# The modulation product of a two-block transformer kernel, made on VectorE between the heads of the first block

## What was changed

The 12 products are made while the heads of the first block run, one for each head and four more. VectorE alone makes each: one multiplication by a per-partition scalar and seven multiply-adds. GpSimd only issues the loads of `w_ada`, into two areas that are free until the gates. TensorE's four matmuls of a block stand ahead of the head's last product. ScalarE and GpSimd make nothing of the modulation, and nothing of it is left in the feed-forward loop or the down projection.

```diff
 def order1():
     return weave(len(GR1), (SB_AT, 3, HEADS, {"sbA": 0, "sbB": 2, "sbC": 3}),
+                 (SB_AT - 1, 3, ADAS, {"ada": 0}),
                  (SB_AT + 3 * HEADS + 1, 3, HEADS, {"dfA": 0, "dfB": 2, "dfC": 3, "dfD": 4}),
...
-    adac = area(lent, 5120, 2, 512)
+    adaw = [area(W, 16768, KT, 512), area(lent, 8192, KT, 512)]
+    adac = area(W, 20864, 2, 512)
...
+        pool.wait_ge(S["gemm1"], 2)
         for j in range(ADAS):
-            w, out = slot(2 + j % 2), adac[:, j % 2, :]
-            pool.wait_ge(S["ada_scaled"], j + 1)
-            pool.wait_ge(S["ada_mm"], j + 1)
-            for k in range(1, ADA_SCALED):
-                if k > 1:
-                    pool.wait_ge(S["ada_step"], j * (ADA_SCALED - 1) + k - 1)
-                nc.gpsimd.tensor_tensor(out, out if k > 1 else w[:, 0, :], w[:, k, :], ALU.add).then_inc(S["ada_step"], 1)
+            if j >= 2:
+                pool.wait_ge(S["ada_sum"], j - 1)
+            pool.dma_start(adaw[j % 2], w_ada[:, 512 * j:512 * j + 512].rearrange("(k p) n -> p k n", p=P)).then_inc(ina[j % 2], 16)
...
             elif kind == "gate":
+                act.wait_ge(S["ada_sum"], ADAS)
...
-        def scale(b, n):
-
-            act.wait_ge(ina[b], n)
-            for k in range(ADA_SCALED):
-                v = slot(2 + b)[:, k, :]
-                last = act.activation(v, v, ACT.Copy, scale=csil[:, k:k + 1])
-            last.then_inc(S["ada_scaled"], 1)
...
+        def modulation(j):
+
+            b, w = j % 2, adaw[j % 2]
+            if j >= 2:
+                dve.wait_ge(S["ada_mm"], j - 1)
+            dve.wait_ge(S["csil"], 1)
+            dve.wait_ge(ina[b], 16 * (j // 2 + 1))
+            st.do(ts(adac[:, b, :], w[:, 0, :], csil[:, 0:1], None, ALU.mult))
+            for k in range(1, KT - 1):
+                st.wait()
+                st.do(stt(adac[:, b, :], w[:, k, :], csil[:, k:k + 1], adac[:, b, :], ALU.mult, ALU.add))
+            st.wait()
+            stt(adac[:, b, :], w[:, KT - 1, :], csil[:, KT - 1:KT], adac[:, b, :], ALU.mult, ALU.add).then_inc(S["ada_sum"], 1)
...
-        def modulation(j, b):
-
-            dve.wait_ge(S["ada_step"], j * (ADA_SCALED - 1) + (ADA_SCALED - 1))
-            for k in range(ADA_SCALED, KT):
-                if k > ADA_SCALED:
-                    dve.wait_ge(S["ada_more"], j * (KT - 1 - ADA_SCALED) + (k - ADA_SCALED))
-                stt(adac[:, b, :], slot(2 + b)[:, k, :], csil[:, k:k + 1], adac[:, b, :], ALU.mult, ALU.add)\
-                    .then_inc(S["ada_more" if k < KT - 1 else "ada_sum"], 1)
...
                 if i == 1 and before:
-                    modulation(j - 1, 1 - b)
                     mlp(j * 2 - 1, 1)
...
+        def ada_mm(j):
+            pe.wait_ge(S["ada_sum"], j + 1)
+            for n in range(4):
+                at = T + 4 * j + n
+                last = mm(pb[7][:, at:at + 1], adac[:, j % 2, P * n:P * n + P], ones[:, 0:1], start=True, stop=True)
+            last.then_inc(S["ada_mm"], 1)
...
             if s == "sbC":
...
+                ada_mm(h)
...
             if s == "dfC":
...
+                if HEADS + h < ADAS:
+                    ada_mm(HEADS + h)
...
         with pe.Fori(0, UPS // 2) as i:
             for b in range(2):
                 up(i * 4 + (2 + 2 * b), i * 8 + (4 + 4 * b))
-                ada_mm(i * 2 + b, b)
-        pe.wait_ge(S["mod_done"], 1)
         for kk in range(FT):
...
-            if kk in (3, 7):
-                ada_mm(ADAS - 2 + kk // 4, kk // 4, 0)
```

More of the change, by code:

```diff
@@ L28 @@
 SLOTS = 4
+ADAS = 12
 DIL = ((128, 1), (512, 4), (2048, 16))
@@ L393, in program @@
         "df_s", "row_max", "row_exp", "df_w", "df_tr", "df_wt", "df_o", "df_sq", "df_ms", "df_rs", "df_out",
-        "x_hi", "x_lo", "w_hi", "w_lo", "up", "up_free", "up_sig", "up_step", "ada_scaled", "ada_step", "ada_more", "ada_sum", "ada_mm", "down", "down_out", "mod_done", "toep_mm", "toep_sum",
+        "x_hi", "x_lo", "w_hi", "w_lo", "up", "up_free", "up_sig", "up_step", "ada_sum", "ada_mm", "down", "down_out", "toep_mm", "toep_sum",
         "rot_mm", "rot_out", "rt_s", "rt_p", "rt_y", "rt_ys", "rt_m", "rt_yc", "rt_sq", "rt_v", "rt_r", "rt_out",
@@ L459, in program @@
     ends1 = [max(g for g, x in enumerate(GR1) if x[0] == p) + 1 for p in range(len(PIECES1))]
-    UPS, ADAS = FF // T, 12
+    UPS = FF // T
     DOWNS = [4, 4, 4, 4, 4, 2]
-    ADA_SCALED = 6
     MLP_GROUPS = 4 * UPS + FT
@@ L528, in up @@
             sp.dma_start(slot(4 + b)[:, :, T:512], src[1]).then_inc(inu[b], 16)
-        def ada(j, b):
-            sp.dma_start(slot(2 + b), w_ada[:, bass.ds(j * 512, 512)].rearrange("(k p) n -> p k n", p=P))\
-              .then_inc(ina[b], 16)
         for b in range(2):
@@ L536, in _ @@
             up(b, b)
-            ada(b, b)
         with sp.Fori(1, UPS // 2) as i:
@@ L541, in _ @@
                 up(i * 2 + b, b)
-                sp.wait_ge(S["ada_sum"], i * 2 + (b - 1))
-                ada(i * 2 + b, b)
         sp.wait_ge(S["w_lo"], 4 * (UPS - 2))
         up(UPS - 1, 0)
-        sp.wait_ge(S["ada_sum"], ADAS - 3)
-        ada(ADAS - 2, 0)
         for j, k in enumerate(DOWNS):
-            if j == 1:
-                sp.wait_ge(S["ada_sum"], ADAS - 2)
-                ada(ADAS - 1, 1)
             sp.wait_ge(S["w_lo"], 4 * (UPS - 1 + j))
@@ L644, in _ @@
             pool.dma_start(lamv[:, n, :], a[name].partition_broadcast(P)).then_inc(S["lam_in"], 16)
+        pool.wait_ge(S["gemm1"], 2)
         for j in range(ADAS):
-            w, out = slot(2 + j % 2), adac[:, j % 2, :]
-            pool.wait_ge(S["ada_scaled"], j + 1)
-            pool.wait_ge(S["ada_mm"], j + 1)
-            for k in range(1, ADA_SCALED):
-                if k > 1:
-                    pool.wait_ge(S["ada_step"], j * (ADA_SCALED - 1) + k - 1)
-                nc.gpsimd.tensor_tensor(out, out if k > 1 else w[:, 0, :], w[:, k, :], ALU.add).then_inc(S["ada_step"], 1)
+            if j >= 2:
+                pool.wait_ge(S["ada_sum"], j - 1)
+            pool.dma_start(adaw[j % 2], w_ada[:, 512 * j:512 * j + 512].rearrange("(k p) n -> p k n", p=P)).then_inc(ina[j % 2], 16)
         pool.wait_ge(S["up_free"], FT + 2)
         pool.wait_ge(S["up_step"], 3 * FT)
-        pool.wait_ge(S["ada_mm"], ADAS + 2)
         pool.wait_ge(S["norm_x"], 16)
@@ L847, in sig, with up @@
             act.activation(fe[:, q, :], pb[2 * q][:, 0:T], ACT.Sigmoid).then_inc(S["up_sig"], 1)
-        def scale(b, n):
-            act.wait_ge(ina[b], n)
-            for k in range(ADA_SCALED):
-                v = slot(2 + b)[:, k, :]
-                last = act.activation(v, v, ACT.Copy, scale=csil[:, k:k + 1])
-            last.then_inc(S["ada_scaled"], 1)
-        def up(j, b, n, ada_n, before):
+        def up(j, b, n, before):
             act.wait_ge(inu[b], n)
@@ L861, in up @@
                     high(j * 4 + i, i, up_group(b, i))
-                if i == 1:
-                    scale(b, ada_n)
                 if i == 0 and before:
@@ L867, in up @@
                     sig(j * 2, 0)
-        act.wait_ge(S["csil"], 1)
-        up(0, 0, 32, 16, False)
+        up(0, 0, 32, False)
         with act.Fori(0, UPS // 2) as i:
-            up(i * 2 + 1, 1, i * 32 + 32, i * 16 + 16, True)
-            up(i * 2 + 2, 0, i * 32 + 64, i * 16 + 32, True)
+            up(i * 2 + 1, 1, i * 32 + 32, True)
+            up(i * 2 + 2, 0, i * 32 + 64, True)
         for kk in range(FT):
@@ L880, in _ @@
                 sig(FT - 1, 1)
-            if kk == 1:
-                scale(1, 16 * (ADAS // 2))
         def high2(n):
@@ L889, in high2 @@
                 act.wait_ge(in2[n // 2 % 4], 16 * (n // 8 + 1 + 3))
-            if n < 4:
-                act.wait_ge(S["ada_sum"], ADAS)
-            else:
+            if n >= 4:
                 unit_used(act, n - 4)
@@ L1107, in _, with modulated @@
         tt(csil, sml[:, 8:16], vrows("c"), ALU.mult).then_inc(S["csil"], 1)
+        def modulation(j):
[10 more added lines that the diff above has]
+            stt(adac[:, b, :], w[:, KT - 1, :], csil[:, KT - 1:KT], adac[:, b, :], ALU.mult, ALU.add).then_inc(S["ada_sum"], 1)
+        def modulated():
+            dve.wait_ge(S["ada_mm"], ADAS)
+            st.do(tt(modT[:, :], pb[7][:, T:T + 48], vrows("b_ada", 48), ALU.add))
+            st.wait()
+            st.do(stt(gsa, modT[:, 8:16], 1.0, vrows("g_mix"), ALU.add, ALU.mult))
+            st.do(stt(gsf, modT[:, 32:40], 1.0, vrows("g_ffn"), ALU.add, ALU.mult))
         def keep1(g):
@@ L1179, in df_step @@
                 dve.wait_ge(S["df_rs"], h + 1)
+                if h == ADAS - HEADS - 1:
+                    modulated()
                 stt(dqT[:, h, :], pb[7][:, 0:T], gsub, ors, ALU.mult, ALU.mult).then_inc(S["df_out"], 1)
@@ L1209, in _ @@
                 part1(s, h if s != "mL" else KT - 1)
+            elif s == "ada":
+                modulation(h)
             elif s[0:2] == "sb":
@@ L1265, in _ @@
             up(i * 2 + 2, 0, True)
```

(3 more changed lines are left out.)

## The computation

```python
def first_block(x, meta, ...):
    xn = rmsnorm(h, norm_mix_g)
    sb_q, sb_k, sb_v, df_q, df_k, df_v = split(xn @ w_in)
    o_sb = stick_breaking heads (8);  o_df = differential heads (8)
    gates = sigmoid(xn @ w_gate + b_gate)
    h = h + (gates[0] * (o_sb @ w_br_sb) + gates[1] * (o_df @ w_br_df)) @ w_out
    hn = rmsnorm(h, norm_ffn_g)
    h = h + (silu(hn @ w_ffn_gate) * (hn @ w_ffn_up)) @ w_ffn_down
    return rmsnorm(h, norm_final_g)

def second_block(x, c, ...):
    mod = silu(c) @ w_ada + b_ada
    sh_a, sc_a, gt_a, sh_f, sc_f, gt_f = split(mod, 6)
    h = rms_norm(x, g_mix) * (1 + sc_a) + sh_a
    ...
    x = x + gt_a * (merged @ w_o)
    h = rms_norm(x, g_ffn) * (1 + sc_f) + sh_f
    x = x + gt_f * moe(h, ...)
    return rms_norm(x, g_final)
```

## Where the time went without the edit

| | |
|---|---|
| median of 3 runs | 2003.88 us (2002.84 to 2004.74) |
| profiled execution: time, span | 2004.4 us, 2002.6 us |
| PE busy | 1905.1 us, 95% |
| PEld busy | 1259.8 us, 63% |
| DVE busy | 693.0 us, 35% |
| ACT busy | 597.5 us, 30% |
| POOL busy | 115.7 us, 6% |

### Profiler output for the unedited kernel

How to read it: one execution, slowest core, us unless ns; L and a number is a source line. 1 busy time by engine, 2 the same in 40 slices (tenths; PEclk the granted TensorE clock), 3 DMA queues, 4 the chain that set the end, 5 groups by cost and what they waited for, 6 DMA issues and landing times.

```text
span 2002.6 us, 27425 instructions
## 1 busy us (share of the span) xinstructions
PE 1905.1 (95%) x11143; PEld 1259.8 (63%) x11144; DVE 693.0 (35%) x1163; ACT 597.5 (30%) x987; POOL 115.7 (6%) x94
## 2 busy tenths in 40 slices
PE   7999989989989899999989999999999999999996
PEld 6666668979989799989854444444444444444443
DVE  1111223769974554555521221221221122122122
ACT  2344457466644446546410000010010100001002
POOL 1000000036540000000000000000000000000000
PEclk9999999999999899999969999999999999999998
DMA  5322323579965464434757999999999999999982
GB/s 165 126 85 84 126 84 116 180 257 323 305 232 182 134 206 160 158 117 167 278 213 323 424 428 428 428 429 427 428 429 428 428 428 429 428 429 427 428 375 107
DMA packets 141072, 568.25 MB, mean 284 GB/s; under 512 B 5520, under 2 KB 77304, under 8 KB 116272
## 3 DMA queue, kind: packets, MB, share of 16 engines
q1 hardware_dynamic: 139600, 561.97, 70.9%
q0 software_dynamic: 1408, 5.38, 0.9%
HBM read 566.26 MB, written 3.43 MB: 284 GB/s over the span
## 4 chain that ended last, share of the span: by engine, by line
PE 85%; DVE 6%; ACT 4%; issue 3%; DVEq 0%; DMA 0%; ACTq 0%; SPq 0%
PE banks L1982 23%; PE banks L2017 11%; PE banks L1630 11%; PE banks L1992 6%; PE banks L1640 6%; PE banks L1642 6%; PE banks L1641 6%; PE banks L1972 3%; PE banks L2031 3%; DVE r_wl L1219 2%; PE banks L1575 1%; PE banks L1759 1%; PE banks L1760 1%; PE banks L1761 1%; ACT s_W L1024 1%
## 5 line engine op out<-in xcount | busy, mean ns | idle before, releaser
L1982 PE MATMUL banks<-s_ring,s_W 128*64 128x512 f32 x2048 | 463.2, 600 | 6.3 <-ACT s_W L1024 6.3
L1982 PEld LDWEIGHTS banks<-s_ring,s_W 128*64 128x64 f32 x2048 | 145.8, 138 | 280.7 <-issue 279.8
L1485 DVE TENSOR_TENSOR s_W<-banks,s_W 128x512 f32<-128x512 f32 x128 | 82.1, 683 | 596.8 <-PE banks L1972 596.8
L2017 PE MATMUL banks<-s_ring,s_W 128*64 128x512 f32 x1024 | 226.8, 595 | 0.4 <-ACT s_W L1028 0.4
L1630 PE MATMUL banks<-s_W,s_ring 128*128 128x256 f32 (+1 forms) x768 | 180.0, 391 | 4.6 <-DVE s_W L1076 4.6
L2017 PEld LDWEIGHTS banks<-s_ring,s_W 128*64 128x64 f32 x1024 | 76.2, 138 | 145.0 <-issue 144.3
L1630 PEld LDWEIGHTS banks<-s_W,s_ring 128*128 128x128 f32 x768 | 146.1, 193 | 33.6 <-issue 10.5
L1288 DVE TENSOR_TENSOR r_w2l<-s_ring,r_w2h 128x1024 fp32r<-128x1024 f32 x96 | 116.9, 1223 | 86.5 <-ACT r_w2h L895 86.2
L1033 ACT ACTIVATE s_W<-banks 128x512 f32<-128x512 f32 x32 | 19.1, 597 | 424.7 <-PE banks L2017 424.7
L1640 PE MATMUL banks<-r_x2h,r_w2h 128*128 128x256 f32 x448 | 131.2, 293 | 6.1 <-DVE r_x2l L1302 6.1
L1992 PEld LDWEIGHTS banks<-s_W 128*128 128x128 f32 x1024 | 123.2, 200 | 13.5 <-issue 11.4
(11 more groups left out here) (375 smaller groups left out, 2896.3 us busy)
## 6 DMA issues: line engine op xcount, KB each, us to landing
s_ring<-in_w_mlp SPq DMA_DIRECT2D x192, 2048.0 KB, 15.6
s_ring<-in_w_in SPq DMA_DIRECT2D x38, 1024.0 KB, 5.1
s_ring<-in_w_in SPq DMA_DIRECT2D x12, 2048.0 KB, 8.1
s_ring<-in_w_ada SPq DMA_DIRECT2D x12, 2048.0 KB, 8.3
s_ring<-in_w_ffn_gate SPq DMA_DIRECT2D x11, 1024.0 KB, 5.4
s_ring<-in_w_ffn_up SPq DMA_DIRECT2D x11, 1024.0 KB, 8.0
s_ring<-in_w_ffn_down SPq DMA_DIRECT2D x5, 2048.0 KB, 7.8
s_ring<-in_w_gate SPq DMA_DIRECT2D x4, 2048.0 KB, 8.0
```

What stands on the lines that cost most here:

```text
L1982: last = mm(pb[b][64 * h:64 * h + 64, :], XgT[:, 2 * c + k, :], slot(c, 2)[:, k, 1024 * h + 512 * b:1024 * h + 512 * b + 512], start=c == ...
L2017: last = mm(pb[2][64 * h:64 * h + 64, :], aT[:, k, 64 * c:64 * c + 64], slot(4 + c, 4)[:, k, 512 * h:512 * h + 512], start=c == 0 and k == ...
```

## On the chip

Faster: a run takes 0.98% less time than it did.

The changed kernel takes 1983.57 us (median of 4 runs, 1982.42 to 1986.83) against 2003.36 us for the kernel before in the same comparison: 19.8 us less, ratio 0.9902 with a 95% interval of 0.9887 to 0.9918. The profiled execution after took 1982.42 us with a span of 1980.5 us.

What follows compares the result with a forecast made beforehand. VectorE was taken to bound the feed-forward loop. Gains of 24 us in loop and down projection, less 7 for moved matmuls and 2 for stalls, gave 15 us less, about 1989 us, between 1979 and 1999 us.

Steps and rivals of the forecast that it cites:

- The mechanism: Feed-forward loop: VectorE bounds it; without the modulation its subtraction falls to about 1.22 us and TensorE sets the pace.
- The step's limit: Feed-forward loop: VectorE then needs some 9.5 us a step, below TensorE's 96 x 0.118 = 11.3 us.
- The loop's gain: Feed-forward loop: eleven steps give back about 2 us each, 22 us, counted as 18 for the start's waits.
- the last stop: The modulation's last stop, counted with the down projection's gain: its removal gives 1 us.
- The down projection's gain: Down projection, first third: 151 matmuls in 23 us would need 18 us at the free rate, 5 us gained.
- the free rate: TensorE running freely: 127 matmuls in 15 us, 118 ns each.
- The heads' cost: Heads: perhaps 7 us for the modulation's matmuls on TensorE's path and 2 us for short stalls.
- TensorE's moved matmuls: Heads, where TensorE is full: modulation matmuls of 11.4 us in all, perhaps 7 us of them on its path.
- The 2 us for stalls: Heads: VectorE's products, some 6 us each, mostly hide behind a projection group; short stalls cost 2 us.
- The strongest way to the other side: Heads: twelve products each pass 3 us to TensorE, 36 against 24 us; with moved matmuls near 2020 us; slower 7%.

## Looking back

### Why the prediction was right in direction and range, and where its terms were off

Forecast were 1989 us, between 1979 and 1999 us; measured were 1983.6 us. The way was right, and the gain of 19.8 us was larger than the forecast 15. The mechanism was the forecast one; its terms were off on both sides, and in part they cancelled: 29.9 us were gained in the feed-forward part where 24 were forecast, and the heads cost 10.7 us where 9 were.

**The cause.** In the feed-forward loop before, VectorE was the bound: it splits each weight for TensorE, and GpSimd's additions slowed that subtraction from 1.22 to 1.60 us while two multiply-adds of the modulation stood in VectorE's list. The change took both away. The loop fell from 151.0 to 128.1 us and the down projection from 70.2 to 63.2 us, with TensorE busy for every microsecond of the second and all but 0.04 of the first. Narrowing GpSimd's additions alone to 8 of 512 columns, with everything else left in place, gave 18.4 us; narrowing VectorE's two multiply-adds alone gave 9.2 us. The larger share is GpSimd's. Added up the two are 27.6 us, more than the change gives: with GpSimd's additions narrowed TensorE no longer waited for the subtraction, so the second step had little left to give. Of the 29.9 us in the two stages 14.5 us had been idle time of TensorE. Another 11.4 us were its modulation matmuls, and these only moved, since they cost about as much again in the heads.

**The place counts as well as the engine.** With the whole product on VectorE but left in the loop the kernel took 2019.9 us, 16.3 us more than before, although the subtraction was at 1.22 us. Between the heads VectorE has room: before the change it was busy for 66 us of the 275 us there.

**The step's limit** was said to pass to TensorE at about 11.3 us. That held: the 1,056 products of the loop took 128.1 us, 11.6 us a step with the start's slow clock in it and 11.5 us in the ten steps behind the first.

**The loop's gain was sized too small.** The forecast counted 22 us for eleven steps and took 4 off because the start of the loop keeps its waits. That deduction was the error. The wait ahead of the first product is there in both kernels (6.6 us before, 6.7 us after) and cancels in a difference. The first step did give back only 0.7 us, 12.8 against 13.5 us, but the second gave 2.8 us and the others 2 us each, beside the last stop. With 1 us for that stop, which measured 1.5 us, the full count was 23 us; 22.9 were measured.

**The down projection's gain was sized too small**, 5 and 1 us for it and the stop before it. Measured were 7.0 us for it alone. The forecast set 151 matmuls in 23 us against the 18 us that 151 take at the free rate, and so counted a group of modulation matmuls of 0.9 us, which left the stage, as if it stayed; a second group of 0.9 us came behind these 23 us. The one wait of the stage, 3.5 us, lay within them.

**The heads' cost was sized too small on one side and too large on the other.** 7 us were expected for TensorE's moved matmuls, out of 11.4 us, without a reason for the share. A block takes 0.91 us on its full path, 10.9 us for twelve, and from the first matmul of the first head to the first one with a split weight behind the heads the stage grew from 272.6 to 283.3 us, by 10.7. The 2 us for stalls did not come: TensorE's waits in the heads are 8.0 and 1.4 us before, the same after, and 7.9 and 1.4 us after with VectorE's multiply-adds narrowed to 8 columns. That the loop began 9.0 us later, just the forecast cost, is chance: in the profiled pair the heads began 1.8 us sooner after than before, which is not the change's doing, since the kernel before with only its loop altered began them 1.7 to 2.7 us sooner as well, and the changed kernel with its modulation matmuls doubled began them as late as the kernel before. The strongest way to the other side, that each head would pass a delay of 3 us to TensorE, did not happen.

**What stays open.** Behind the feed-forward part the profiled executions differ by another 1.1 us (two norms, 19.7 against 18.6 us, with a clock of 0.74 against 0.88) and -2.3 us (everything after). No run was made for these. From the end of the down projection to the end of the span it is 1356.5 us before and 1355.3 us after, and 1354.1 to 1355.5 us in three kernels in which only the loop and the down projection were altered, so these differences are of the size that executions show anyway. With them and the earlier start the profiled spans differ by 22.1 us, where the medians differ by 19.8.

### What to carry to other kernels

Look for an engine whose operations take longer in one stage than in another with the same shape: 1.60 against 1.22 us pointed at the neighbour that was slowing it, and narrowing that neighbour's additions gave 18.4 us, nearly as much as the whole change. Work that depends on nothing near it belongs in a stage where the engine that makes it idles and the bound is another; moving it all to VectorE in the full stage made this kernel 16.3 us slower. In a difference of two kernels leave out what both have, as the waits at a stage's start.

### What the runs showed of the hardware that was not expected

TensorE's granted clock fell without a pause. With the one-column matmuls of the modulation made twice, the changed kernel had it at 1.00 until 90 us and then at 0.50, which is 1.2 instead of 2.4 GHz, until about 97 us, and TensorE had not been idle; before the fall it had made sixteen one-column matmul instructions in 1.81 us and begun the six larger ones behind them. Eight of the twelve doubled groups were followed by such a fall 0.9 to 3.7 us after their start; none of the single groups of the changed kernel was. The runs of the kernel with the doubled groups spread over 19 us. The Trainium skill, page "TensorE: Matmul & The Clock Gate", section "HAM oscillation — how this bites in real kernels", gives pauses of TensorE as the reason for such falls; here the measurement differs, and it decides. Which part of the work lowers the clock was not isolated.

Less work made a kernel slower: with VectorE's multiply-adds narrowed to 8 of 512 columns the changed kernel took 1993.3 instead of 1983.6 us. Its profiled execution has a wait of 3.5 us for a weight load that the other has not, and a lower clock after a pause that the other went through at full clock; what brought these about was not isolated.
